# Loading the first three weight blocks of an eight-core encoder step in two halves each

## The chip, the cores and the metric

The kernel runs as one program on eight cores of one Trainium2 chip. Each core has a matrix engine (PE), a vector engine (DVE), a scalar engine (ACT), a general engine (POOL, which also issues DMAs through a queue of its own, q0 in the profile) and a sync engine (SP, which issues DMAs through q1). Sixteen DMA engines per core move the data of both queues. The metric is the device time in microseconds (us) of the slowest of the eight cores, as the median of several runs.

## The reference

The reference is one inference step of a two-layer streaming encoder with a model width of 1024. Its first layer is attention over a sliding window of 128 tokens, with 16 query heads and 4 key/value heads of 64 columns; its second layer is a chunked gated MLP. Each layer ends in a squared-ReLU MLP and a gated embedding. Only the start of the first layer matters here:

```python
n = rms_norm(h, g_mix[i])
qkv = h @ w_qkv                                     # h is the n of the caller
q = qkv[..., :N_HEADS * HEAD_DIM]...                # 1024 columns of queries
k = qkv[..., N_HEADS * HEAD_DIM:(N_HEADS + N_KV_HEADS) * HEAD_DIM]...   # 256 columns of keys
v = qkv[..., (N_HEADS + N_KV_HEADS) * HEAD_DIM:]...                     # 256 columns of values
q = rms_norm(q, q_g)
k = rms_norm(k, k_g)
```

The outputs are the hidden states of prompt and sample tokens, the last key and value rows, and the normalised rows of the open chunk.

## The kernel before

Each core takes half a prompt sequence (2048 tokens) and 128 sample tokens, in two stages of 1024 tokens; the sample tokens go with the second stage. Within a stage the tokens are worked on in groups: group 0 and group 1 of 512 tokens each, and in the second stage group 2 of 128. Activations lie transposed, with 128 of the 1024 model columns on the partitions and eight such chunks c = 0 to 7 beside each other (tile hT, and its normalised form nT in bf16).

The order of the work is one list, ORDER, which every engine's program walks through in turn and from which it issues its own share. Steps of the list that matter here:

- `sq`, `nm`, `rs`, `ap` of ("n0", group 0): ACT squares a chunk of hT as soon as it has arrived (L1259), PE adds it up over the partitions with a matrix of ones (L1012), ACT makes the reciprocal root (L1334, L1336), and DVE multiplies each chunk and writes nT (L1462), eight instructions.
- `kp`: 128 columns of keys against 512 tokens, eight matmuls (L1048), one per chunk c; there are two such steps for a group, then `vp`, one for each 128 tokens, which makes the 256 value columns (L1063).
- `qp`: 128 columns of queries, eight matmuls (L1048 too), eight such steps. Each is written in two parts of four matmuls.
- `hb`: the norm of the head columns of one such step: squares on ACT (L1259), a matmul (L1055), a reciprocal root on ACT (L1357, L1359), and the product on DVE (L1492 for keys, L1483 for queries).
- `psq` and `nm` of ("n0", group 1): the same sum of squares for group 1, but the squares are made by POOL (L1725) into two buffers in turn, so that POOL waits for PE to have read the one before. These steps are threaded among the `qp` steps of group 0.

Weights lie in DRAM as float32, in blocks of 128 partitions by 8 chunks by 512 columns, 16 KB for a partition in one piece. POOL's DMAs bring them to one of six buffers wr0 to wr5 and make them bf16 on the way; the profile gives sizes as written, 1024 KB for a block. Block `wkv` holds 256 key columns and then 256 value columns; `wq0` and `wq1` hold 512 query columns each. POOL waits for the first two chunks of x, and then issues wkv, wq0 and wq1 one behind the other (L1674). SP issues the eight chunks of x for group 0 at once (L1749, float32, 2 KB for a partition), waits until wq0 is complete and issues the tokens of the halo (L1755), waits until wq1 is complete and issues the eight chunks of x for group 1 (L1749 again). PE waits for a block's semaphore ahead of the first matmul that uses it.

Of the kernel before, what the change touches and what calls it, by code (L numbers as in the profile page):

```python
# [111 lines left out]
def small(gi):  # L112
    return gi in ("h", 2)
# [324 lines left out]
def weights_of(s):  # L438

    k, st = s[0], s[1]  # L440
    if k in ("kp", "vp"):
        return ["wkv"]
    if k == "qp":
        return ["wq%d" % (s[3] // 4)]
    if k == "wo":
        return ["wo%d" % (s[3] // 4)]
    if k == "w1":
        return ["%s%d%d" % ("c" if s[2] == 0 and s[4] and s[3] < 16 else "a", s[2], s[3] // 4)]
    if k == "w2":
        return ["b%d%d" % (s[2], s[3])]  # L450
    if k == "pg":
        return ["g%d%d" % (s[2], s[4] // 4)]
    if k == "pp":
        return ["p%d" % s[2]]
    if k == "vv":
        return ["v%d" % s[3]]
    if k == "uu":
        return ["u%d" % s[2]]
    if k == "wx":
        return ["x%d" % s[2]]  # L460
    return []
# [32 lines left out]
RAW = Count()  # L494
SG = Count()
WLAST = {}
WBLOCKS = []
WSLOT = {}
WGONE = {}
# [2 lines left out]
def place_weights():  # L502

    first, last = {}, {}
    for i, s in enumerate(ORDER):
        for name in weights_of(s):
            first.setdefault((name, s[1]), i)
            last[name, s[1]] = i
    WBLOCKS.extend(sorted(first, key=first.get))
    slots = [None] * NWB  # L510
    loads = [0] * NWB
    for block in WBLOCKS:
        i = min(range(NWB), key=lambda j: (-1, j) if slots[j] is None else (last[slots[j]], j))
# [7 lines left out]
def tabulate():  # L521
# [20 lines left out]
    for s in ORDER:  # L542
# [132 lines left out]
        for name in weights_of(s):  # L675
            WLAST[name, st] = job

# [6 lines left out]
def build_program():  # L684
# [42 lines left out]
    def sem(name):  # L727
        return es.enter_context(nc.semaphore(name))
# [110 lines left out]
    kvi = sem("kv_cleared")  # L839

    wl = [sem(f"w_loaded{i}") for i in range(NWB)]
    xl = [[sem(f"x_loaded{gi}_{c}") for c in range(8)] for gi in range(3)]
    ys = [[sem(f"y_stored{gi}_{c}") for c in range(8)] for gi in range(2)]
    ys2 = sem("y_stored2")
# [24 lines left out]
    def wview(name, st, a, b):  # L869
        return wring[WSLOT[name, st][0]][:, 0:a * b].rearrange("p (c f) -> p c f", c=a)  # L870
# [31 lines left out]
    def span(st, gi):  # L902
        return (0, 128) if gi == "h" else groups_of(st)[gi]
# [32 lines left out]
    def pe_program():  # L936
        pe = nc.tensor
        seen = set()

        def first(key):  # L940
            new = key not in seen
            seen.add(key)
            return new

        def weights(name, st, a, b):
            if first((name, st)):
                slot, value = WSLOT[name, st]
                pe.wait_ge(wl[slot], value)
            return wview(name, st, a, b)

        def bank(job):
            b, n = BANK[job]
            if n > 1:
                pe.wait_ge(ev[b], n - 1)
            return pb[b], full[b]
# [15 lines left out]
        for s in ORDER:  # L971
            k, st = s[0], s[1]
            if k == "nm":
                ph, gi = s[2:4]
                n = span(st, gi)[1]
                b, use = BANK["rs", st, ph, gi]
# [3 lines left out]
                if packed(ph, gi):  # L980
                    for c in range(8):
                        i = PSQ["psq", st, ph, gi, c // 4 * 4]
# [19 lines left out]
                if pooled(ph, gi):  # L1002
                    i = PSQ[("psq",) + sq[1:]]
# [9 lines left out]
            elif k == "nc":  # L1013
                _, _, gi = s
                t0, n = span(st, gi)
                out, _ = bank(s)
# [12 lines left out]
            elif k in ("kp", "qp"):  # L1029
                _, _, gi, c, half = s  # L1030
                t0, n = span(st, gi)
                w = weights(weights_of(s)[0], st, 8, 512)
                if half == 0:
                    out, done = bank(s[:4])
                else:
                    b, _ = BANK[s[:4]]
                    out, done = pb[b], full[b]
# [6 lines left out]
                for i, kc in todo:  # L1044
                    normed(st, "nh" if gi == "h" else "n0", gi, kc)
                    x = nTh[:, kc, :] if gi == "h" else nT[:, kc, t0:t0 + n]
                    f = f0 + 128 * i
# [3 lines left out]
            elif k == "hb":  # L1051
                n = head_cols(s[1:])
                out, _ = bank(s)
                pe.wait_ge(sqs, SQ[s])
                pe.matmul(out[:, 0:n], blk1[:], sqr[(RING[s] - 1) % 3][:, 0:n], start=True, stop=True).then_inc(stat, 1)  # L1055
            elif k == "vp":
                _, _, gi, t = s
                w = weights("wkv", st, 8, 512)
                out, done = bank(s)
                for kc in range(8):  # L1060
# [4 lines left out]
            elif k == "sc":  # L1065
                _, _, t, g, half = s
# [7 lines left out]
                out, done = bank(s)  # L1074
                pe.matmul(out[:], identb[:], bias4[:, pbi:pbi + 2, :].rearrange("p a b -> p (a b)").unsqueeze(1).to_broadcast([128, 2, 256]), start=True, stop=False)  # L1075
                for hl in range(2):
                    c = (g // 2) * 4 + 2 * half + hl
# [7 lines left out]
            elif k == "pv":  # L1085
                _, _, t, g = s
                out, done = bank(s)
# [3 lines left out]
                for hh in range(4):  # L1091
                    sc = ("sc", st, t, g, hh // 2)
                    evicted(sc)
                    slot, half = PU[sc]
# [4 lines left out]
            elif k == "ss":  # L1099
# [4 lines left out]
                out, done = bank(s)  # L1104
# [12 lines left out]
            elif k == "spv":  # L1117
                _, _, g = s
                out, done = bank(s)
# [3 lines left out]
                slot, half = PU["ss", st, g, 1]  # L1123
# [6 lines left out]
            elif k == "tr":  # L1130
# [4 lines left out]
                out, done = bank(s)  # L1135
# [5 lines left out]
            elif k == "wo":  # L1141
                _, _, gi, dc, half = s
                t0, n = span(st, gi)
                w = weights("wo%d" % (dc // 4), st, 8, 512)
                for t in tiles_of(t0, n):
                    evicted(("tr", st, t))
                if half == 0:
                    out, done = bank(s[:4])
                else:
                    b, _ = BANK[s[:4]]  # L1150
                    out, done = pb[b], full[b]
# [4 lines left out]
            elif k == "w1":  # L1156
                _, _, l, f, gi = s
                t0, n = span(st, gi)
                w = weights(weights_of(s)[0], st, 8, 512)
                out, done = bank(s)  # L1160
# [4 lines left out]
            elif k == "w2":  # L1165
                _, _, l, dc, gi = s
                t0, n = span(st, gi)
                w = weights("b%d%d" % (l, dc), st, 32, 128)
                out, done = bank(s)
# [6 lines left out]
            elif k == "pp":  # L1176
                _, _, l, gi, dc = s
# [4 lines left out]
                out, done = bank(s)  # L1182
# [4 lines left out]
            elif k == "pg":  # L1187
                _, _, l, gi, dc = s
                t0, n = span(st, gi)
                wg = weights("g%d%d" % (l, dc // 4), st, 8, 512)  # L1190
                out, done = bank(s)
                for i in range(4 if gi == 2 else 1):
                    f = (dc + i) % 4 * 128
# [7 lines left out]
            elif k == "vv":  # L1201
                _, _, gi, j, t = s
                w = weights("v%d" % j, st, 8, 384)
                out, done = bank(s)
# [10 lines left out]
            elif k == "uu":  # L1215
                _, _, g, j, gi = s
                t0, n = span(st, gi)
                w = weights("u%d" % g, st, 8, 384)
                out, done = bank(s)
# [3 lines left out]
            elif k == "sp":  # L1223
                _, _, g, j, gi = s
                t0, n = span(st, gi)
                out, done = bank(s)
# [7 lines left out]
            elif k == "wx":  # L1234
                _, _, dc, gi = s
                t0, n = span(st, gi)
                w = weights("x%d" % dc, st, 24, 128)
                out, done = bank(s)
# [402 lines left out]
    def pool_program():  # L1641
        pool = nc.gpsimd
# [12 lines left out]
        def load_p(st, l):  # L1655
            n = span_all(st)
            pool.dma_start(out=pT[:, :, 0:n], in_=pTd[l, :, :, st * TP:st * TP + n]).then_inc(pl, 16)

        def load_block(i):
            name, st = WBLOCKS[i]  # L1660
            src = source[name]
            gone = WGONE[name, st]
            if gone:
                b, _ = BANK[WLAST[gone]]
                pool.wait_ge(full[b], FULL[WLAST[gone]])
                if gone == ("p0", 0):
                    load_p(0, 1)
                elif gone == ("p0", 1):
                    load_p(1, 1)
            a, f = src.shape[1], src.shape[2]  # L1670
            if i == 0:
                for c in range(2):
                    pool.wait_ge(xl[0][c], 16)
            pool.dma_start(out=wview(name, st, a, f), in_=src).then_inc(wl[WSLOT[name, st][0]], 16)  # L1674

        for i in range(3):
            load_block(i)
        pool.dma_start(out=bias4[:], in_=cbias).then_inc(bl, 16)

        after = {("psq", 0, "n0", 1, 7): [3, 4, 5]}  # L1680
        for i in range(NWB, len(WBLOCKS)):
            job = WLAST[WGONE[WBLOCKS[i]]]

            if WBLOCKS[i] in (("wo0", 1), ("wo1", 1), ("a00", 1)):
                job = ("psq", 1, "n0", 1, 7)
            after.setdefault(job, []).append(i)
        for s in ORDER:
            if s[0] == "clear":
                st = s[1]
                if st:  # L1690
                    for gi in range(2):
                        b, _ = BANK["w2", st - 1, 1, 7, gi]
# [16 lines left out]
            elif s[0] == "psq":  # L1709
                _, st, ph, gi, c = s  # L1710
                n = span(st, gi)[1]
                i = PSQ[s]
# [13 lines left out]
            if s[0] == "sq" and s[4] > 0 and s in SU.at:  # L1726
                _, st, ph, gi, c = s
# [8 lines left out]
            for i in after.pop(job, []):  # L1736
                load_block(i)
                if i == NWB - 1:
                    load_p(0, 0)
# [71 lines left out]
    act_program()  # L1811
    dve_program()
    pe_program()
    es.close()
    return nc
# [116 lines left out]
```

## Time and profile before

| | |
|---|---|
| Time, median of 3 runs | 2015.65 us (2014.02 to 2016.72) |
| Profiled execution, its own time | 2014.72 us |
| Its span, slowest core (core 1) | 2013.1 us |
| Spans of the eight cores | 2008.5 to 2013.1 us |
| PE busy | 1934.8 us, 96% |
| DVE, ACT, POOL busy | 43%, 38%, 15% |
| Chain that ended last | PE 87%, DVE 5%, issue 3%, ACT 3%, DMA 1% |

The span goes from the first to the last instruction of a core; the device time has a little more around it. The chain that ended last is followed back from the last instruction, at each step to what released it, so its shares say which engine's work the end depends on. Windows below are in us from the start of the span. A DMA queue's row gives packets, MB as written, and the time that the packets took, as a share of sixteen engines' time in the window; with several packets in flight on an engine that share can pass 100%.

### The profile page before, as it was taken

Reading aid. Unit: us, or ns where it says so; the run is one execution under the profiler, and the core shown is the slowest. Engines: PE = TensorE matmul, PEld = TensorE weight load, DVE = VectorE, ACT = ScalarE, POOL = GpSimd, SP = SyncE. Lnnn points to the kernel's source line nnn. Section 1 sums busy time; section 2 is a strip of 40 time slices with the busy share of each in tenths; the row PEclk is TensorE's granted clock in tenths of the full one; section 3 lists DMA queues with packets and bytes.
Section 4 is the critical chain, followed back from the end, with each engine's and each line's share of the span. In section 5 each row is a group of like instructions: output and inputs, shape, how many; then the busy total and the mean of one; then the engine's idle time right before and its main releaser. Section 6 shows DMA issues by size and latency. Waiting matters only on the chain.

```text
span 2013.0 us, 34892 instructions; the slowest of 8 cores (2008.5 to 2013.1 us)
## 1 busy us (share of the span) xinstructions
PE 1934.8 (96%) x11764; PEld 997.0 (50%) x11764; DVE 869.8 (43%) x1732; ACT 758.3 (38%) x1541; POOL 299.7 (15%) x353
## 2 busy tenths in 40 slices
PE   6899999999999999998889999999999999999998
PEld 2554444446554444443455455545555545555544
DVE  2554421385562233117454443127756621343226
ACT  4774421263332333114676442115543322332113
POOL 2111102230001200113302110113100012000110
PEclk9899999999999999999999999999999999999999
DMA  8715573344434543428732455321653324434312
GB/s 190 131 28 100 99 126 65 57 74 79 79 65 74 100 79 69 84 53 219 122 59 39 80 99 106 63 48 34 121 111 64 64 53 79 84 63 72 66 22 95
DMA packets 40435, 166.78 MB, mean 83 GB/s; under 512 B 6328, under 2 KB 10936, under 8 KB 28728
## 3 DMA queue, kind: packets, MB, share of 16 engines
q0 software_dynamic: 23936, 137.44, 39.6%
q1 hardware_dynamic: 16328, 27.12, 4.4%
q8 instruction: 100, 1.64, 0.3%
q14 instruction: 71, 0.58, 0.1%
HBM read 290.96 MB, written 11.80 MB: 150 GB/s over the span
## 4 chain that ended last, share of the span: by engine, by line
PE 87%; DVE 5%; issue 3%; ACT 3%; DMA 1%; POOL 0%; DVEq 0%; SPq 0%; ACTq 0%; POOLq 0%
PE pb L1163 23%; PE pb L1174 23%; PE pb L1243 9%; PE pb L1221 8%; PE pb L1213 8%; PE pb L1199 4%; PE pb L1048 3%; PE pb L1153 3%; DVE nT L1462 1%; PE pb L1083 1%; PE pb L1075 1%; PE pb L1232 1%; DVE ad L1584 1%; PE pb L1185 1%; PE pb L1097 1%
## 5 line engine op out<-in xcount | busy, mean ns | idle before, releaser
L1163 PE MATMUL pb<-nT,wr 128*128 128x512 bf16 (+1 forms) x2560 | 480.5, 347 | 2.5 <-ACT rstd L1334 1.8
L1174 PE MATMUL pb<-arena,wr 128*128 128x512 bf16 (+1 forms) x2560 | 471.9, 347 | 0.0
L1174 PEld LDWEIGHTS pb<-arena,wr 128*128 128x128 bf16 x2560 | 229.1, 98 | 241.6
L1163 PEld LDWEIGHTS pb<-nT,wr 128*128 128x128 bf16 x2560 | 227.9, 98 | 238.7 <-issue 3.2
L1546 DVE TENSOR_TENSOR arena<-ad 128x512 bf16<-128x512 f32 x320 | 198.8, 639 | 302.8 <-ACT ad L1393 302.8
L1393 ACT ACTIVATE ad<-pb 128x512 f32<-128x512 f32 x320 | 163.5, 531 | 280.7 <-PE pb L1163 279.3
L1327 ACT ACTIVATE nT<-hT,cn_t 128x512 bf16<-128x512 f32 (+1 forms) x144 | 92.3, 647 | 351.6 <-DVE hT L1557 176.0
L1555 DVE TENSOR_TENSOR tp<-pb,rstd 128x512 f32<-128x512 f32 (+1 forms) x80 | 48.9, 611 | 340.8 <-PE pb L1174 340.6
L1221 PE MATMUL pb<-nT,wr 128*128 128x512 bf16 (+1 forms) x960 | 191.9, 347 | 0.0
L1213 PE MATMUL pb<-wr,nT 128*128 128x384 bf16 x1088 | 181.8, 330 | 3.0 <-ACT arena L1414 2.5
L1243 PE MATMUL pb<-arena,wr 128*128 128x512 bf16 (+1 forms) x960 | 178.8, 349 | 2.5 <-DVE tp L1632 2.1
L1259 ACT ACTIVATE sq<-hT 128x512 bf16<-128x512 f32 (+1 forms) x178 | 100.5, 567 | 190.7 <-DVE hT L1557 178.3
L1213 PEld LDWEIGHTS pb<-wr,nT 128*128 128x128 bf16 x1088 | 107.3, 99 | 76.7 <-issue 8.5
L1243 PEld LDWEIGHTS pb<-arena,wr 128*128 128x128 bf16 x960 | 86.1, 98 | 94.6 <-issue 5.2
L1199 PE MATMUL pb<-nT,wr 128*128 128x512 bf16 (+1 forms) x640 | 128.1, 347 | 0.0
L1674 POOL DMA_DIRECT2D wr<-w x72 | 39.4, 547 | 587.9 <-PE pb L1163 398.7
L1530 DVE TENSOR_TENSOR hT<-pb,hT 128x512 f32<-128x512 f32 (+1 forms) x80 | 48.6, 608 | 166.9 <-PE pb L1243 145.2
L1221 PEld LDWEIGHTS pb<-nT,wr 128*128 128x128 bf16 x960 | 83.2, 98 | 70.7
L1431 ACT ACTIVATE arena<-pb 128x512 bf16<-128x512 f32 (+1 forms) x120 | 63.5, 533 | 129.0 <-PE pb L1221 125.2
L1048 PE MATMUL pb<-nT,wr 128*128 128x512 bf16 (+1 forms) x400 | 91.8, 361 | 13.7 <-DVE nT L1462 5.4
L1604 DVE SCALAR_TENSOR_TENSOR tp<-arena 128x384 bf16<-128x384 bf16 x136 | 74.4, 563 | 68.8 <-ACT arena L1416 54.6
L1734 POOL TENSOR_TENSOR rstd<-rstd,sq 128x512 f32<-128x512 f32 (+1 forms) x66 | 67.8, 1027 | 236.4 <-ACT sq L1259 236.1
(162 smaller groups left out, 1757.0 us busy)
## 6 DMA issues: line engine op xcount, KB each, us to landing
wr<-w POOLq DMA_DIRECT2D x72, 1024.0 KB, 10.1
wr<-w_v POOLq DMA_DIRECT2D x16, 768.0 KB, 8.4
wr<-w_u POOLq DMA_DIRECT2D x16, 768.0 KB, 8.0
wr<-w_x POOLq DMA_DIRECT2D x16, 768.0 KB, 7.7
yT<-hT SPq DMA_DIRECT2D x34, 256.0 KB, 2.2
hT<-xT SPq DMA_DIRECT2D x32, 256.0 KB, 4.9
wr<-w_g POOLq DMA_DIRECT2D x8, 1024.0 KB, 10.1
wr<-w_q POOLq DMA_DIRECT2D x4, 1024.0 KB, 14.3
```

The source lines that it names most:

```text
L1048: ins = pe.matmul(out[:, i * n:(i + 1) * n], w[:, kc, f:f + 128], x, start=(kc == 0), stop=(kc == 7))
L1163: ins = pe.matmul(out[:, 0:n], w[:, kc, f % 4 * 128:(f % 4 + 1) * 128], nT[:, kc, t0:t0 + n], start=(kc == 0), stop=(kc == 7))
L1174: ins = pe.matmul(out[:, 0:n], w[:, f, :], hidg[gi][:, f, :], start=(i == 0), stop=(i == 31))
L1199: ins = pe.matmul(out[:, i * n:(i + 1) * n], wg[:, kc, f:f + 128], nT[:, kc, t0:t0 + n], start=(kc == 0), stop=(kc == 7))
L1213: ins = pe.matmul(out[:, 0:384], nT[:, kc, t * 128:(t + 1) * 128], w[:, kc, :], start=(kc == 0), stop=(kc == 7))
L1221: ins = pe.matmul(out[:, 0:n], w[:, kc, j * 128:(j + 1) * 128], nT[:, kc, t0:t0 + n], start=(kc == 0), stop=(kc == 7))
L1243: ins = pe.matmul(out[:, 0:n], w[:, f, :], prd[f // 3][:, f % 3, t0:t0 + n], start=(f == 0), stop=(f == 23))
L1259: act.activation(sqr[(i - 1) % 3][:, 0:n], src, AF.Square).then_inc(sqs, 1)
L1327: act.activation(nT[:, c, t0:t0 + n], hT[:, c, t0:t0 + n], AF.Copy, scale=cnt[:, g:g + 1]).then_inc(nas, 1)
L1393: act.activation(r[:, 0:n], pb[b][:, 0:n], AF.Relu).then_inc(ev[b], 1)
L1546: dve.tensor_tensor(hidg[gi][:, f, :], r[:, 0:n], r[:, 0:n], ALU.mult).then_inc(hids, 1)
L1604: dve.scalar_tensor_tensor(tph[SSQ[s] % 2][:, 0:384], x, 1.0, x, ALU.mult, ALU.mult, accum_out=ssq_t[:, t * 8 + j:t * 8 + j + 1]).then_inc ...
```

## The change

Each of the three blocks wkv, wq0 and wq1 of the first stage is loaded by two DMAs instead of one, the first for columns 0 to 255 of every chunk and the second for columns 256 to 511. In DRAM a partition's part of one such DMA is eight pieces of 1 KB, 2 KB apart, instead of one piece of 16 KB, and in the buffer eight pieces of 512 bytes. The first half gets a new semaphore; the second signals the block's old one. PE waits for the first half's semaphore ahead of every first use of a block, and for the old one only where columns of the second half are used: `vp`, and `qp` steps whose place in the block is 2 or 3. SP's two waits stay on the old semaphores.

```diff
+HALVED = ("wkv", "wq0", "wq1")
...
+    wh = [sem(f"first_half_loaded{i}") for i in range(len(HALVED))]
...
-        def weights(name, st, a, b):
+        def weights(name, st, a, b, half=1):
+            if st == 0 and name in HALVED:
+                if first((name, "half")):
+                    pe.wait_ge(wh[HALVED.index(name)], 16)
+                if half == 0:
+                    return wview(name, st, a, b)
             if first((name, st)):
                 slot, value = WSLOT[name, st]
                 pe.wait_ge(wl[slot], value)
...
-                w = weights(weights_of(s)[0], st, 8, 512)
+                w = weights(weights_of(s)[0], st, 8, 512, 0 if not small(gi) and c % 4 < 2 else 1)
...
+            if st == 0 and name in HALVED:
+                pool.dma_start(out=wview(name, st, a, f)[:, :, 0:256], in_=src[:, :, 0:256]).then_inc(wh[HALVED.index(name)], 16)
+                pool.dma_start(out=wview(name, st, a, f)[:, :, 256:512], in_=src[:, :, 256:512]).then_inc(wl[WSLOT[name, st][0]], 16)
+                return
             pool.dma_start(out=wview(name, st, a, f), in_=src).then_inc(wl[WSLOT[name, st][0]], 16)
```

POOL's row, at the very start of the program. Before, with x_loaded0_0 and x_loaded0_1 the semaphores of the first two chunks of x, and x_loaded1_0 that of the first chunk of group 1:

```order
L1674 DMA wr0<-w_kv 128x4096 [waits x_loaded0_0,x_loaded0_1]
L1674 DMA wr1<-w_q 128x4096
L1674 DMA wr2<-w_q 128x4096
L1678 DMA bias4<-cbias 128x768
L1694 MEMSET arena 128x4608
L1695 MEMSET arena 128x36
L1725 TENSOR_TENSOR tp<-hT 128x512 [waits x_loaded1_0]
```

And now, the same place on POOL (the lines of the file have moved on by a few):

```order
L1682 DMA wr0<-w_kv 128x8x256 [waits x_loaded0_0,x_loaded0_1]
L1683 DMA wr0<-w_kv 128x8x256
L1682 DMA wr1<-w_q 128x8x256
L1683 DMA wr1<-w_q 128x8x256
L1682 DMA wr2<-w_q 128x8x256
L1683 DMA wr2<-w_q 128x8x256
L1689 DMA bias4<-cbias 128x768
L1705 MEMSET arena 128x4608
```

Six DMAs stand where three stood, each with eight pieces for a partition, and everything behind them on POOL comes three issues later.

PE's row from the first keys to the first queries, before; w_loaded0 to w_loaded2 are the semaphores of wkv, wq0 and wq1, norm_applied counts the chunks of nT:

```order
L1048 MATMUL pb<-nT,wr 128x512 [waits w_loaded0,norm_applied]
L1048 MATMUL pb<-nT,wr 128x512 [waits norm_applied] x7
L1048 MATMUL pb<-nT,wr 128x512 x8
L1063 MATMUL pb<-wr,nT 128x256 x8
L1055 MATMUL pb<-sq,blk 128x512 [waits evicted3,square]
```

And now, with first_half_loaded0 the new semaphore of wkv's first half:

```order
L1055 MATMUL pb<-nT,wr 128x512 [waits first_half_loaded0,norm_applied]
L1055 MATMUL pb<-nT,wr 128x512 [waits norm_applied] x7
L1055 MATMUL pb<-nT,wr 128x512 x8
L1070 MATMUL pb<-wr,nT 128x256 [waits w_loaded0]
L1070 MATMUL pb<-wr,nT 128x256 x7
L1062 MATMUL pb<-sq,blk 128x512 [waits evicted3,square]
```

No matmul moved; the wait for the whole of wkv moved from the first matmul of the keys to the first of the values, sixteen matmuls later.

## Rows read from the trace of the kernel before

**Rows 1.** Spans and granted clock of the cores, core 1 being the slowest.
```profile
core 1: 2013.1 us, clock 0.988
core 2: 2008.5 us, clock 0.991
core 7: 2013.0 us, clock 0.989
```

**Rows 2.** The page: PE's busy time, and the chain that ended last by engine.
```profile
PE 1934.8 (96%) x11764; PEld 997.0 (50%) x11764; DVE 869.8 (43%) x1732; ACT 758.3 (38%) x1541; POOL 299.7 (15%) x353
...
PE 87%; DVE 5%; issue 3%; ACT 3%; DMA 1%; POOL 0%; DVEq 0%; SPq 0%; ACTq 0%; POOLq 0%
```

**Rows 3.** Chain of waits, core 1, 8 to 26 us: start, length, what.
```profile
8.24 11.69 DMA wr<-w_kv
19.93 0.24 issue
20.17 5.65 PE pb L1048 x16
```

**Rows 4.** Timeline, core 1: start, length, engine, line, operation, [idle before <- releaser].
```profile
9.19 0.63 ACT L1259 ACTIVATE sq<-hT 128x512 bf16<-128x512 f32 x1 [0.85 <-DMA hT<-xT]
...
10.50 3.98 POOL L1694 MEMSET arena<- 128x4608 bf16 x1
...
16.29 5.39 DVE L1462 SCALAR_TENSOR_TENSOR nT<-hT,cn_t,rstd 128x512 bf16<-128x512 f32 x8 [13.08 <-ACT rstd L1336]
...
25.66 1.04 PE L1063 MATMUL pb<-wr,nT 128*128 128x256 bf16 x8
...
28.59 3.09 DVE L1492 SCALAR_TENSOR_TENSOR arena<-pb,cn_t,ad 64x512 bf16<-64x512 f32 x4 [6.90 <-ACT ad L1359]
...
31.82 4.48 PE L1048 MATMUL pb<-nT,wr 128*128 128x512 bf16 x20 [0.54 <-DVE arena L1492]
```

**Rows 5.** Timeline, core 7, the same stretch.
```profile
16.13 0.63 ACT L1259 ACTIVATE sq<-hT 128x512 bf16<-128x512 f32 x1 [2.04 <-DMA hT<-xT]
...
19.10 5.39 DVE L1462 SCALAR_TENSOR_TENSOR nT<-hT,cn_t,rstd 128x512 bf16<-128x512 f32 x8 [15.81 <-ACT rstd L1336]
20.00 7.75 PE L1048 MATMUL pb<-nT,wr 128*128 128x512 bf16 x16 [2.51 <-DVE nT L1462]
...
27.59 1.04 PE L1063 MATMUL pb<-wr,nT 128*128 128x256 bf16 x8
```

**Rows 6.** DMA queue q0, core 1, windows 9.5:11, 11:12, 12:13, 13:20, 13:16: packets, MB, share.
```profile
q0 software_dynamic: 2, 0.02, 14.0%
...
q0 software_dynamic: 11, 0.09, 61.0%
...
q0 software_dynamic: 20, 0.16, 86.8%
...
q0 software_dynamic: 150, 1.10, 98.5%
...
q0 software_dynamic: 56, 0.46, 99.7%
```

**Rows 7.** Timeline, core 1: SP's issues that wait for wq0 and wq1.
```profile
26.32 0.33 SPq L1755 DMA_DIRECT2D arena<-xhT  x1
...
33.58 4.72 SPq L1749 DMA_DIRECT2D hT<-xT  x8
...
44.40 0.38 SPq L1761 DMA_DIRECT2D arena<-wsT  x1
```

**Rows 8.** Timeline, core 1: POOL's squares of group 1 and their matmuls.
```profile
36.37 2.17 POOL L1725 TENSOR_TENSOR tp<-hT 128x512 bf16<-128x512 f32 x2 [21.70 <-DMA hT<-xT]
41.10 0.59 PE L1012 MATMUL pb<-tp,ones_d 128*128 128x512 bf16 x2
...
46.61 2.04 POOL L1725 TENSOR_TENSOR tp<-hT 128x512 bf16<-128x512 f32 x2 [0.51 <-PE pb L1012]
```

**Rows 9.** DMA queue q1, core 1, windows 5:8, 8:9.5, 9.5:11, with only x under way.
```profile
q1 hardware_dynamic: 396, 0.73, 101.5%
...
q1 hardware_dynamic: 201, 0.37, 90.6%
...
q1 hardware_dynamic: 211, 0.38, 88.1%
```

**Rows 10.** DMA queue q0, core 1, window 1000.2:1001.2, pieces of 256 bytes read.
```profile
q0 software_dynamic: 586, 0.07, 114.8%
```

**Rows 11.** Groups of POOL by form: busy, mean ns of one.
```profile
L1706 POOL DMA_DIRECT2D arena<-cvv x4 | 3.0, 768 | 0.0
...
L1674 POOL DMA_DIRECT2D wr<-w_q x4 | 2.2, 552 | 6.4 <-PE pb L1174 6.4
```

## The prediction

> **What bounds the kernel now.** I read the cores' spans first, then the chain of waits over the first 60 us, then the timeline of the same stretch on two cores, and last the DMA queues in short windows. The spans show that two cores end together at 2013.1 and 2013.0 us while core 2 is 4.6 us ahead [rows 1], so a gain counts only as far as all late cores share it. The page says that PE is busy for 96% of the span, and that the chain lies on PE for 87% [rows 2]; the edit touches only the first 40 us, so what it can give is a part of PE's idle time there, and what it can take is whatever it delays.
>
> On core 1 the chain goes from the issue of wkv at 8.24 us through its 11.69 us to landing, and the sixteen key matmuls run from 20.17 us [rows 3]. But DVE writes the eight chunks of nT from 16.29 to 21.68 us, 0.67 us each [rows 4]. So the first matmul could start at 16.96, and the eighth not before 21.68: PE waits for wkv, and close behind that wait stands the norm. On core 7 the norm is already the later one: the last chunk of x is squared at 16.13 only, nT is written from 19.10 to 24.49, and the keys, released by DVE, begin at 20.00 and last 7.75 us [rows 5].
>
> The second thing that starts from these loads is group 1. SP issues its x only when wq1 is complete, at 33.58 [rows 7]; POOL squares it from 36.37; PE reads the first two squares at 41.10 and stands in that order whatever else is ready [rows 8].
>
> **The change part by part.** *The first half of wkv.* The weight queue had finished 2 + 11 + 20 = 33 packets by 13 us [rows 6]. From 13 to 20 it did 150, of which 16 are completion entries, so 134 of data, 19.1 a us. A block is 128 packets, one for a partition: all 128 would be through at 13 + 95/19.1 = 18.0, and the landing is at 19.93 [rows 3], 1.9 us later for the slowest engine. The bytes of one half correspond to 64 packets: 13 + 31/19.1 = 14.6, with the same 1.9 us it lands at 16.5, and about 0.7 us later with what is found below for dearer pieces. That is the time at which nT's first chunk is ready (16.96). The wait for the weights is thus gone within 0.3 us, and next late is the norm.
>
> *The keys, paced by the norm.* Core 7 shows what this looks like: from the end of nT (24.49) to the first value matmul (27.59) it takes 3.1 us [rows 5]. On core 1 that gives 21.68 + 3.1 = 24.8 for the values instead of 25.66 [rows 4], a gain of 0.9 us. Core 7 gains nothing from this part.
>
> *The end of x for group 0.* Packets of both queues share the sixteen engines. From 12 to 13 us the weight queue has 87% of their time with 20 packets [rows 6], each of them (13 to 16 us: 56 packets in 0.997 x 48 = 47.9 engine-us) 855 ns long. A late x packet stands behind such ones. Pieces a sixteenth as long let it pass sooner. On core 1 ACT's squares from 9.19 would follow without a gap and end at most 0.8 us earlier; on core 7 the last chunk's wait of 2.04 us [rows 5] could shrink. I take half of each, 0.4 and 1.0 us. The advance at the keys is then 1.3 us on core 1 and 1.0 on core 7.
>
> *The other new waits.* The values need all of wkv at 24.4; it lands at 19.93, with 13% more of its moving time and the issue at 21.4, and even with half more at 24.8. Queries 2 and 3 need wq0's second half, queries 4 and 5 wq1's first. SP's halo issue shows wq0 there at 26.32 [rows 7], and queries begin at 31.8 [rows 4]. These waits cost nothing; behind each stands PE's whole queue, but none is near being late.
>
> *POOL.* It issues six DMAs instead of three. One of a whole block takes 552 ns; the only one cut into several pieces for a partition (four, cvv) takes 768 [rows 11]. Bounds for eight pieces are 552 and, with the step of 216 ns for three more pieces continued over seven, 1056 ns; I take 850. The first half is issued 0.3 us later than the block was, and the six last 5.1 us instead of 1.7, so the clearing of the key tile ends at 14.5 + 3.4 = 17.9 [rows 4]. DVE writes keys into it from 28.59 [rows 4], and POOL then has nothing to do until 36.37 [rows 8]: hidden with 9 us to spare.
>
> *The price of the pieces.* This decides. Three blocks now move as 6144 pieces of 1 KB read, 512 bytes written, instead of 384 of 16 KB. Before, 16 KB take 855 ns, so 53 ns for 1 KB by bytes alone. The nearest rows: x moves as 2 KB pieces, 808 packets in three windows with 48.7 + 21.7 + 21.1 = 91.5 engine-us [rows 9], 113 ns each, or 127 if the 88 or so completion entries among them cost nothing: 57 to 64 ns for 1 KB, that is 7 to 19% more than now. On the far side, 256-byte pieces with the same conversion take 18.4 engine-us / 586 = 31 ns [rows 10]; if all of that were a cost for each piece whatever its size, 1 KB would take 53 + 31 = 84 ns, 58% more. Below the 53 there is 50 (the cheapest x window, 100 ns for 2 KB), a gain of 6%. I take 13%, the middle of the x rows, which are nearest in size.
>
> *What the price does.* wq1's data moves from about 10.7 us, where q0's first packets are, to 33.5, so 22.8 us. 13% of it is 3.0, with 0.3 for the issue 3.3 us of delay for SP's second wait, and so for all x of group 1. Its slack: POOL's second square ends at 38.54, PE wants it at 41.3 [rows 8], 2.8 us. The last chunk has landed at 44.40, when SP goes on [rows 7], and POOL wants it at 47.6, 3.2 us. So the first pair binds, and PE reads it 3.3 - 2.8 = 0.5 us later than before. The 1.3 us won at the keys is waited away there. Behind it the group's norm and values follow in the same chain.
>
> *Sum:* +0.5 us. On the profiled execution 2014.72 becomes 2015.2; its span of 2013.1 and the 1.6 around it are in that number. The median of the runs is 0.9 above it, so I state it as 2015.65 + 0.5 = 2016.2 us. A measurement of this kernel can tell about 0.2% from no change, which is 4.0 us; this is inside.
>
> **The rivals.**
> *Bytes alone decide (forecast's mechanism, price near 53 ns).* For it: x moved at 50 ns for 1 KB in one window. Against: 61 in another [rows 9]. Then the delay is 0.3 us, far inside the slack, and the 1.3 us stay: 2014.4 us.
>
> *The pieces are dear: slower.* One mechanism: each piece of wq1 has a fixed price, SP's wait for w_loaded2 ends late, x of group 1 is late, and PE stands at the first square of group 1. Its price is r x 22.8 + 0.3 - 2.8 us. It costs nothing up to r = 11%, passes 4.0 us at r = 29%, and at the bound of 58% is 10.7. For it: rows 10. Against it: the 256-byte pieces are smaller by four than these, and x's pieces show only a small part of such a price. In the middle between 29 and 58% the time is 2015.65 + 7.4 = 2023.1 us.
>
> *A fixed price for each DMA.* The mechanism here would be three more completions in wq1's way, and the rows bound it by what lies between the last packet and the landing of a block, 1.9 us [rows 3, 6]: 5.7 + 0.3 - 2.8 = +3.2, 2018.9 us. Against it, q0 is 98.5% busy from 13 to 20 us, across the end of wkv [rows 6], so a queued DMA hides it. The Trainium skill ("DMA: Bandwidth & Descriptors", Anatomy of one DMA) gives each DMA of this path about 2.0 us beside its bytes; an estimate from that page, if nothing hid it, would be 6.0 + 0.3 - 2.8 = +3.5 us.
>
> *More room for x.* All of the wait for late x goes, 0.8 on core 1 and 2.0 on core 7, the price of the pieces is nil, and the slowest core gains 0.9 + 0.8 = 1.7 to 2.0: 2013.8 us. For it speaks core 7's 2.04 us behind long packets; against it, that all late cores must have it.
>
> *The half comes no earlier,* because the two halves of a block run mixed. Then the first key waits as now and the delay at group 1 stays: +0.5 us again, with the keys at 20.2.
>
> **How the numbers follow.** Chances: forecast 0.40, with the mixed halves' 0.04 on top at the same time; bytes alone 0.26; dear pieces 0.18; price for each DMA 0.07; more room for x 0.05. Faster by over 0.2% needs 4 us, which none of these reaches; with what a median can be off I leave 0.03. Slower by over 0.2% is the dear pieces, 0.18, and 0.02 from the fixed price: 0.20. Within is 0.77. The range: below, 2013.3 takes in both gains with half a us of scatter; above, 2022.0 reaches into the dear pieces, r up to 39%, and leaves some 0.12 above and 0.05 below.
>
> **What would show it.** First key matmul near 17.0 us on core 1, released by DVE, not by a DMA: the half works. Value matmuls at about 24.4 (with x's 0.4). The time of q0's packets in 13:16 divided by their number: 60 ns by the forecast, 53 and 84 at the ends. SP's second x issue at 36.9: the price; at 33.9 the bytes alone; past 40 the dear pieces. PE's wait ahead of the first L1012 of group 1, released by POOL, about 1.8 us: the place where it is given back. The prediction is wrong if that wait is missing while q0's packets are dear, if PE's keys still wait for a DMA, or if anything past 60 us changes.

## The result and the profile after

The changed kernel is slower: the ratio of its time to the time before is 1.0027, with a 95% interval of 1.0017 to 1.0037, so 3.4 to 7.5 us, with 5.4 in the middle (0.0027 x 2015.3). The medians of 14 runs each are 2021.85 and 2015.32 us; they also hold disturbed runs, in which the cores of a die show a lower granted clock, and the ratio leaves these out. The profiled execution took 2019.61 us, its cores' spans are 2012.1 to 2018.4 us.

Where it went stands in the first 56 us. Each number is the median of the eight cores, in us from the start of a core's span; the readings are the starts of the instructions named.

| | before | after | shift |
|---|---|---|---|
| DVE writes the first chunk of nT | 17.1 | 16.8 | -0.3 |
| First key matmul | 20.05 | 17.95 | -2.1 |
| First value matmul | 25.96 | 26.18 | +0.2 |
| SP's issue behind wq0 | 26.36 | 29.04 | +2.7 |
| SP's issue behind wq1 (x of group 1) | 33.48 | 38.54 | +5.1 |
| POOL's first square of group 1 | 36.71 | 41.46 | +4.8 |
| First matmul on such a square | 41.39 | 42.64 | +1.2 |
| Reciprocal root of group 1 | 51.36 | 55.05 | +3.7 |
| First matmul of the output projection | 117.49 | 121.19 | +3.7 |

From the reciprocal root on the shift stays as it is: 3.7 us at the root and 3.7 at the output projection, 60 us later. The mean of the eight cores' spans is 2016.0 us after and 2011.9 before, as the mean of the runs: +4.1. Why the slowest core shows more than the mean is open.

The timeline of core 1 after the change, to hold against [rows 4, 7, 8]:

```profile
17.17 5.39 DVE L1469 SCALAR_TENSOR_TENSOR nT<-hT,cn_t,rstd 128x512 bf16<-128x512 f32 x8 [13.98 <-ACT rstd L1343]
18.07 8.64 PE L1055 MATMUL pb<-nT,wr 128*128 128x512 bf16 x16 [2.51 <-DVE nT L1469]
26.50 1.45 PE L1070 MATMUL pb<-wr,nT 128*128 128x256 bf16 x8
...
28.56 0.33 SPq L1766 DMA_DIRECT2D arena<-xhT  x1
...
38.72 3.63 SPq L1760 DMA_DIRECT2D hT<-xT  x8
42.26 2.04 POOL L1736 TENSOR_TENSOR tp<-hT 128x512 bf16<-128x512 f32 x2 [24.30 <-DMA hT<-xT]
43.45 0.38 PE L1019 MATMUL pb<-tp,ones_d 128*128 128x512 bf16 x1 [0.94 <-POOL tp L1736]
...
45.21 1.04 POOL L1736 TENSOR_TENSOR tp<-hT 128x512 bf16<-128x512 f32 x1 [0.91 <-DMA hT<-xT]
46.55 1.04 POOL L1736 TENSOR_TENSOR tp<-hT 128x512 bf16<-128x512 f32 x1 [0.30 <-DMA hT<-xT]
...
48.29 2.04 POOL L1736 TENSOR_TENSOR tp<-hT 128x512 bf16<-128x512 f32 x2 [0.70 <-DMA hT<-xT]
...
55.13 0.67 ACT L1341 ACTIVATE rstd<-pb,epsb 128x512 f32<-128x512 f32 x1
```

On this core the keys are released by DVE and not by a DMA, 2.1 us sooner than before, and then last 8.64 us instead of 5.65. The values begin at 26.50, where they began at 25.66. SP's issue for group 1 stands at 38.72 instead of 33.58, and POOL waits for x not only ahead of its first square but again ahead of its third, fourth and fifth, at 45.21, 46.55 and 48.29.

Six of the eight cores have their keys released by DVE. On the other two, cores 6 and 7, nT began early (16.7 and 16.3) and PE still waited for the first half of wkv, until 17.82 and 18.72. Core 7:

```profile
18.72 5.86 PE L1055 MATMUL pb<-nT,wr 128*128 128x512 bf16 x16 [4.04 <-DMA wr<-w_kv]
```

POOL's own part came as forecast: the clearing of the key tile begins at 13.81 and ends at 17.8, and a split DMA takes 873 ns:

```profile
L1682 POOL DMA_DIRECT2D wr<-w_q x2 | 1.7, 873 | 0.0
```

The weight queue of core 1 after, in the windows 13:20, 20:26, 26:33, and then 33:34 to 38:39 one by one (packets, MB as written, share of sixteen engines' time):

```profile
q0 software_dynamic: 2072, 1.05, 124.6%
...
q0 software_dynamic: 1895, 0.96, 131.5%
...
q0 software_dynamic: 1630, 0.87, 113.4%
...
q0 software_dynamic: 165, 0.09, 67.7%
...
q0 software_dynamic: 75, 0.04, 38.2%
...
q0 software_dynamic: 62, 0.04, 28.0%
...
q0 software_dynamic: 97, 0.06, 42.8%
...
q0 software_dynamic: 67, 0.05, 34.0%
...
q0 software_dynamic: 22, 0.02, 12.0%
```

From 13 to 20 us it moved 1.05 MB; before it was 1.10 [rows 6]. That is 5% less, but core 1 had moved the least of the eight before. The median of the cores is 1.02 MB against 1.17 in 13:20, 13% less, and 1.97 against 2.15 over 13:26, 9% less.

The larger part of the delay stands at the end. From the packets of the traces (median of the cores), half of the three blocks' bytes are through at 23.0 us against 21.7 before, 80% at 28.9 against 27.5, 90% at 31.6 against 29.2, and the last at 38.2 against 32.9. So the delay is 1.3 to 1.4 us up to four fifths of the bytes, and over 5 us at the end. In 34:36 the queue is at 28 to 38% of the share, against over 110% in the windows up to 33 us, and the tokens of the halo, in SP's queue, take another 37%. Behind 36 us the halo has little left, and the weight queue alone is at 43, 34 and 12%. SP's queue in 34:35 and in 36:37:

```profile
q1 hardware_dynamic: 35, 0.14, 37.1%
...
q1 hardware_dynamic: 13, 0.03, 9.0%
```

The reading that fits is that most engines are through and a few still have pieces. It is inferred from the shares, as the views give no row for one engine. The block's semaphore wants all sixteen, so wq1 is complete when the last of them is. Before, the same queue had little left after 33 us (33:40, core 1):

```profile
q0 software_dynamic: 58, 0.07, 5.5%
```

### The profile page after: what moved, and what is told of

Read it like the earlier page. It is cut to its first block, busy times and chain, and to the rows that moved or that the text cites. A ratio compares the mean times of both kernels' runs of the same rounds, so it can differ in the third digit from the quotient of the medians.

```text
span 2018.4 us, 34898 instructions; the slowest of 8 cores (2012.1 to 2018.4 us)
## 1 busy us (share of the span) xinstructions
PE 1937.8 (96%) x11764; PEld 999.4 (50%) x11764; DVE 868.8 (43%) x1732; ACT 758.8 (38%) x1541; POOL 303.5 (15%) x356
## 4 chain that ended last, share of the span: by engine, by line
PE 86%; DVE 5%; issue 3%; ACT 3%; DMA 2%; POOL 0%; DVEq 0%; SPq 0%; ACTq 0%; POOLq 0%
PE pb L1170 23%; PE pb L1181 23%; PE pb L1250 9%; PE pb L1228 8%; PE pb L1220 7%; PE pb L1206 4%; PE pb L1160 3%; PE pb L1055 3%; DVE nT L1469 1%; DMA wr<-w_q 1%; PE pb L1090 1%; PE pb L1082 1%; PE pb L1239 1%; PE pb L1192 1%; DVE ad L1591 1%
```

## The experiments

All stamps are medians of the eight cores, as in the table above. In the diffs `wl` and `wh` are the semaphores of the second and the first DMA of a block.

| | keys | values | wq1 complete | root, group 1 | ratio to before (95%) |
|---|---|---|---|---|---|
| before | 20.05 | 25.96 | 33.48 | 51.36 | |
| changed kernel | 17.95 | 26.18 | 38.54 | 55.05 | 1.0027 (1.0017 to 1.0037) |
| contig | 17.75 | 25.89 | 32.95 | 51.24 | 1.0007 (0.9998 to 1.0017) |
| chunks | 17.23 | 25.44 | 32.88 | 50.77 | 1.0002 (0.9992 to 1.0012) |
| dramcontig | 17.43 | 25.45 | 36.81 | 53.92 | one run, 2019.14 us |
| onlykv | 17.78 | 25.39 | 34.78 | 51.08 | 0.9990 (0.9963 to 1.0016) |
| quarters | 17.96 | 25.36 | 39.95 | 56.41 | 1.0022 (0.9987 to 1.0057) |
| spfirst | 17.70 | 25.69 | (first half 33.80) | 52.09 | 1.0005 (0.9995 to 1.0015) |
| wholewait | 21.27 | 27.05 | 37.84 | 54.61 | 1.0028 (1.0017 to 1.0039) |
| interleave | 17.67 | 23.92 | 33.17 | 49.68 | 0.9992 (0.9981 to 1.0002) |
| interleave_whole | 19.72 | 24.97 | 33.14 | 50.43 | one run, 2014.85 us |
| combined | 17.56 | 24.34 | (chunks 0 to 3 28.97) | 49.57 | 0.9993 (0.9983 to 1.0002) |

**The pieces or the number of DMAs: contig.** Six DMAs and all waits as in the changed kernel, but each moves one 8 KB piece for a partition.

```diff
-w_q = din("w_q", [2, 128, 8, 512])
+w_q = din("w_q", [2, 128, 2, 8, 256])      # w_kv alike; columns 0 to 255 of all chunks first
-pool.dma_start(out=wview(name, st, a, f)[:, :, 0:256], in_=src[:, :, 0:256]).then_inc(wh...)
+pool.dma_start(out=wring[slot][:, 0:2048], in_=src[:, 0]).then_inc(wh...)
+# the second DMA alike, matmuls read their columns from the new places
```

> Two halves of 256 columns for each block as in the changed kernel, with the same semaphores and waits, but wkv, wq0 and wq1 lie half-major in DRAM and in the buffer, so each of the six DMAs moves one piece of 8 KB for a partition. Theory (small pieces make the slowest engine's share late): SP's wait for wq1 ends near 33.5 to 34.5 us as before and not at 38.5; keys still begin near 18.0, group 1's reciprocal root is at 50.5 to 51.5 (before 51.4, changed kernel 55.1), time 0 to 1.5 us under before. Rival (three more DMAs and completions cost it): wq1 at 37 to 38.5, root at 54 to 55, time +3 to +5 us.

wq1 was complete at 32.95 and the root stood at 51.24. The number of DMAs and of their completions costs nothing at wq1; the delay is gone with the small pieces. But the time is not under before either, where the theory had 0 to 1.5 us: the keys begin 2.3 us sooner, and the values where they did.

**The same without another layout: chunks.** The first DMA brings chunks 0 to 3 with all columns, the second chunks 4 to 7.

```diff
-...[:, :, 0:256], in_=src[:, :, 0:256]
+...[:, 0:4, :], in_=src[:, 0:4, :]
-...[:, :, 256:512], in_=src[:, :, 256:512]
+...[:, 4:8, :], in_=src[:, 4:8, :]
```

> Each block in two DMAs by chunks (0 to 3, then 4 to 7, all 512 columns), 8 KB pieces, layout of the kernel before; PE waits for the first DMA ahead of a step's first four matmuls and for the second ahead of its last four. Theory of small pieces: wq1 complete at 33.5 to 34.5, keys from about 18 with the fifth waiting until wkv is there (20 to 21), root of group 1 at 51 to 51.5, time within 1 us of before. Rival of the number of DMAs: wq1 at 37 to 38.5, time +3 to +5 us.

wq1 at 32.88, root at 50.77, time as before. This kernel on core 1, DVE, keys, values and SP's issue behind wq1:

```profile
16.25 5.39 DVE L1469 SCALAR_TENSOR_TENSOR nT<-hT,cn_t,rstd 128x512 bf16<-128x512 f32 x8 [13.07 <-ACT rstd L1343]
17.15 8.64 PE L1055 MATMUL pb<-nT,wr 128*128 128x512 bf16 x16 [2.51 <-DVE nT L1469]
25.58 1.32 PE L1070 MATMUL pb<-wr,nT 128*128 128x256 bf16 x8
...
32.80 6.22 SPq L1760 DMA_DIRECT2D hT<-xT  x8
```

The expectation had the fifth matmul wait for the second DMA; the whole run of sixteen is exactly as long as in the changed kernel, so no such wait is seen beside DVE's pace (nT's fifth chunk is there at 19.6).

**Which side of the transfer: dramcontig.** The DRAM side as in contig, the buffer as in the changed kernel.

```diff
-pool.dma_start(out=wview(...)[:, :, 0:256], in_=src[:, :, 0:256])
+pool.dma_start(out=wview(...)[:, :, 0:256], in_=src[:, 0])     # src half-major, 8 KB in one piece
```

> As the changed kernel, but with the halves of the three blocks contiguous in DRAM (8 KB for a partition and DMA); in the buffer the pieces of 512 bytes stay. In the second stage the three blocks come in two halves as well, off the path. Theory 1 (the cut into small pieces counts, on whichever side it is): wq1 complete at 38 to 39, as in the changed kernel. Theory 2 (it is the 2 KB stride of the reads in DRAM): wq1 at 33 to 34, root of group 1 near 51.

wq1 at 36.81, 3.3 us later than before where the changed kernel is 5.1. So the smaller part of the delay, 1.7 us, goes with the stride of the reads, and the larger stays with the 512-byte pieces of the buffer. Neither theory stated this division, and it rests on one profiled run.

**A third of it: onlykv.**

```diff
-HALVED = ("wkv", "wq0", "wq1")
+HALVED = ("wkv",)
```

> Only wkv in column halves, wq0 and wq1 whole. Theory of small pieces: a third of the delay, wq1 at 34.5 to 35.5, root of group 1 at 51 to 52.5, time 0 to +1.5 us against before. Rival (the delay comes from mixing small pieces with SP's x traffic at the start, so from wkv alone): wq1 at 37 to 38.5, time +4.

wq1 at 34.78, 1.3 us of delay for one block of the three, root at 51.08, no later than before. A delay of 1.3 us at wq1 costs nothing at the root here, where the values also begin 0.6 us sooner.

**Twice as many pieces: quarters.**

```diff
+for i in range(4):                    # each with its own semaphore
+    pool.dma_start(out=wview(...)[:, :, 128*i:128*i+128], in_=src[:, :, 128*i:128*i+128])
```

> Each block in four DMAs of 128 columns: 16 pieces of 512 bytes read and 256 written for a partition in place of 8 of 1 KB read; PE and SP wait for both quarters where the changed kernel waits for a half. Theory of small pieces, with a price for each piece: the delay of wq1 against before (5.1 us for twice 8 pieces) at least doubles, wq1 at 43 us or later, time +9 us or more against before. Rival (price by bytes and by the number of DMAs, which chunks and contig already speak against): wq1 near 39 to 41, time +5 to +7.

wq1 at 39.95: 6.5 us of delay and not ten. A theory by which each piece has a fixed price falls with this, and the rival's numbers (39 to 41) hold, though its reason, the number of DMAs, was refused by contig. The queue of core 1 looks different, too, in 13:20 and in 33:40:

```profile
q0 software_dynamic: 3858, 0.97, 152.1%
...
q0 software_dynamic: 2097, 0.67, 90.1%
```

By the median of the cores the queue moves 0.99 MB in 13:20, where the changed kernel moves 1.02 and the kernel before 1.17; in 20:26 it moves 0.72, against 0.96 and 0.99. In 33:40 this queue alone has core 1's engines at 90%, with 0.67 MB. So with 256-byte writes the whole queue is slower, and with 512-byte writes it is mostly its end that is late. Why the end is late is open. The time of this kernel, with an interval from 0.9987 to 1.0057, is told apart neither from before nor from the changed kernel.

**Whether it goes through SP's wait: spfirst.**

```diff
-sp.wait_ge(wl[WSLOT["wq1", 0][0]], 16)
+sp.wait_ge(wh[HALVED.index("wq1")], 16)
```

> The changed kernel, but SP issues x of group 1 when the first half of wq1 is complete and not the second. Theory that the loss passes through SP's wait: x issued about 35 us, root of group 1 at 51.5 to 53, so 2 to 3.5 us of the loss come back, time +0 to +2 us against before. Rival (x is late because the engines are still full of pieces, not because of when it is issued): x lands as late as in the changed kernel, root near 55, time +4 us.

x was issued at 33.80 instead of 38.54, and the root came at 52.09, 3.0 us sooner than in the changed kernel. The time is 1.0005 of before. Most of the loss passes through this one wait, as forecast. The rival has a part in it too: x was issued only 0.3 us later than before, and POOL's first square still came 3.2 us later (39.91 against 36.71), so x itself took longer to land while the rest of wq1 was under way.

**What the half waits give: wholewait.** The six DMAs stay; PE waits for both halves ahead of a block's first use.

```diff
-w = weights(weights_of(s)[0], st, 8, 512, 0 if not small(gi) and c % 4 < 2 else 1)
+w = weights(weights_of(s)[0], st, 8, 512)
```

> The six DMAs of the changed kernel, but PE waits for both halves ahead of the first use of each block: the cost of the split without what the half waits give. Theory that the keys' lead is waited away at group 1: keys from 21 to 22 instead of 18, values 26 to 27 (changed kernel 26.2), root of group 1 at 55 as in the changed kernel within 0.5 us, time +4 to +5.5 us. Rival (the lead still counts): root 2 us later than the changed kernel, near 57, time +6 to +7.

The keys began 3.3 us later than in the changed kernel, the values 0.9 later, the root at 54.61 against 55.05, and the ratio is 1.0028 against 1.0027. The early keys are worth nothing that these runs can show in this place. wq1 was complete 0.7 us sooner in this profiled run, which may be why the root is not later.

**Why early keys give no early values: interleave.** Chunk halves, and the two key steps in turn.

```diff
-for c in [("kp", st, gi, p) for p in range(2)]:
-    out.append(([c + (0,), c + (1,)], 8 * n))
+out.append(([c + (0,) for c in keys], 8 * n))      # chunks 0 to 3 of both
+out.append(([c + (1,) for c in keys], 8 * n))      # chunks 4 to 7 of both
```

> The chunk halves (8 KB pieces), and in the first stage the two key steps are written in turn: four matmuls of each with chunks 0 to 3, then four of each with chunks 4 to 7. Theory (an early load gives nothing because the first eight key matmuls are paced by nT, 0.67 us each, and the other eight stand behind them): values begin at 24.0 to 24.9 (chunks 25.4, before 26.0), root of group 1 at 49.5 to 50.3, time 0.5 to 2 us under before. Rival (PE's slow first matmuls, or group 1's x, set it anyway): values earlier but root within 0.4 us of 50.8, time as before.

Core 1 of this kernel:

```profile
17.69 5.88 PE L1059 MATMUL pb<-nT,wr 128*128 128x512 bf16 x16 [2.50 <-DVE nT L1473]
23.40 1.04 PE L1074 MATMUL pb<-wr,nT 128*128 128x256 bf16 x8
```

The same sixteen matmuls from nearly the same start last 5.88 us where they lasted 8.64. Core 1 is one of the two shortest; by the table's medians it is 6.25 us from the first key to the first value instead of 8.23. The values begin at 23.92, 2.0 us under before. The root is at 49.68. Two things are in the 2.8 us of core 1. One is the order: only five matmuls are left when DVE has written nT's last chunk, where it was nine. The other is PE's pace, and core 2 of the same run parts them, as its matmuls stayed at the slow pace of 0.43 us up to the last one:

```profile
17.98 7.18 PE L1059 MATMUL pb<-nT,wr 128*128 128x512 bf16 x16 [2.51 <-DVE nT L1473]
```

From 8.64 to 7.18 is the order, and from 7.18 to 5.88 the pace.

**Its control: interleave_whole.** The kernel before, with only the order of the key steps changed.

> The kernel before with its whole blocks, and only the key steps written in turn. Theory: keys start at 20 when wkv is there, most of nT is ready, the order changes nothing: values at 25.5 to 26.2, root at 51 to 51.8. Rival (the order alone gives it): values near 24.5.

Values at 24.97 and root at 50.43: with the order alone the values come 1.0 us sooner, which the theory had denied. The keys began 0.3 us sooner in this one run, so 0.7 to 1.0 us are the order's. The early first half gives another 1.05 on top, about half of the 2.0 us.

**Together: combined.** interleave, with SP's second wait on wq1's first DMA.

> interleave, and SP issues x of group 1 when wq1's chunks 0 to 3 are complete. Theory: x issued near 30 us, all its squares early, root of group 1 at 49 to 50, set by the keys' chain alone; time 1 to 2.5 us under before. Rival (wq1's second half now shares the engines with x and holds up the queries): root 51 or later, no gain.

x issued at 28.97, root at 49.57, 0.1 us from interleave: once the lateness of wq1 is gone, the keys' chain sets the root, and an earlier x adds nothing. Output projection at 115.46, 2.0 us under before. The ratio to before is 0.9993 (0.9983 to 1.0002), median 2013.96 against 2015.63 us: its interval lies wholly under the changed kernel's. It is better than the kernel before by the stamps, but by its time that is not proved.

## Why the prediction was right and where it missed

The sign and the way were right: the delay at wq1, passed on by SP's wait to the squares of group 1, though not to the first pair, as forecast. The size was not. 0.5 us was forecast and 5.4 measured, above the bound of 4.0 us that I had called telling and inside the stated range. The terms that missed most are the price of the pieces, taken too low, and the slack behind it, taken too large. The steps in their order:

*The first half arrives in time.* Right on six cores, released by DVE. 17.0 was forecast for the first key matmul; on core 1 it is 18.07, as nT began 0.9 us later there than before, and PE starts 0.9 us after DVE and not the 0.67 taken (core 7 before has 0.90, [rows 5]). On cores 6 and 7 PE still waited for the DMA, one of the signs that I had named for being wrong; even so core 7's values came 3.2 us sooner than before (24.42 against 27.59).

*The keys, paced by the norm.* Missed. A lead of 0.9 us at the values was forecast, and core 1's values came 0.8 us late. The 3.1 us from the end of nT to the first value matmul, read from core 7 [rows 5], was 3.9 on core 1 (17.17 + 5.39 = 22.56 to 26.50). The rows of PE alone show what is in it, here 22:23 and 24:25 to 27:28 on core 1 after (PE's busy time and its matmuls, the granted clock, then the DMA engines' share and GB/s):

```profile
22.00:23.00 1.00, 0.88 (x2) 1.00 1.37 161
...
24.00:25.00 1.00, 1.00 (x4) 1.00 1.29 159
25.00:26.00 1.00, 1.00 (x3) 1.00 1.32 163
26.00:27.00 1.00, 1.00 (x5) 1.00 1.24 150
27.00:28.00 1.00, 1.00 (x8) 1.00 1.17 133
```

On this core the key matmuls, of 512 columns, start 0.43 us apart where they stand back to back, the pace of 1.2 GHz, and so to the last of the sixteen. The column of the granted clock shows 1.00 throughout, but the trace has no record of the clock ahead of 27.34 us here, nor ahead of 24.33 in the kernel before, and the column prints 1.00 where it has none. Where the record begins the matmuls go over to the pace of 2.4 GHz: in the kernel before among the keys, from 0.43 to 0.22 us, and here only among the values, whose 256 columns go from 0.21 to 0.11 us. In the kernel before, core 1's PE ran its keys from 20.17 without a gap, and was at the fast pace in 25:26:

```profile
24.00:25.00 1.00, 1.00 (x5) 1.00 0.87 147
25.00:26.00 1.00, 1.00 (x8) 1.00 1.27 205
```

The 0.8 us that the 3.1 lacked are this pace. Behind nT's last chunk PE has nine matmuls. Core 7 before ran the last four of the nine at the fast pace of 0.22 us, and core 1 after ran all nine at 0.43: four times 0.21 is 0.84. The early start did not bring the fast pace sooner: by the median of the cores it came at 26.0 us, at 25.1 before, and at 26.1 in wholewait, whose keys began 3.3 us later and ran without gaps. In interleave, where PE had gaps only up to its fourth key matmul, it came at 22.9. So what an early start wins went back, in matmuls at half pace behind DVE. That gaps are what holds the pace down is argued from these four runs; none of them changes the gaps alone.

*The end of x for group 0.* Half right. Cores 6 and 7 had been late with x, and their nT began at 18.8 and 19.1; now it begins at 16.7 and 16.3. But core 1's moved from 16.3 to 17.2. The median over the cores gained 0.3 us, with 0.4 and 1.0 forecast.

*The other new waits and POOL.* Right. 850 ns were taken for a split DMA, 873 measured; the key tile was clear at 17.8, 17.9 forecast. No wait for a second half stood on the path.

*The price of the pieces.* With the slack, this is the term that missed. 13% was taken; from the delay of wq1 it is (5.06 - 0.3)/22.8 = 21%, between the forecast and the point of 29% that I had named for the dear pieces. The bounds of -6 and 58% held it. What was wrong in kind: I priced the average piece, and read from the x rows [rows 9] what a piece costs there. For the average that was not bad, as the rate fell by 13% in 13:20 and by 9% over 13:26 (median of the cores). But up to four fifths of the bytes this had cost only 1.4 us, and wq1 was late by the end of the queue. A completion is the time of the slowest engine, and the 1.9 us between the average and the landing that stood in my own working [rows 3, 6] should have been allowed to grow. The sign that I had named for the price, the time of q0's packets in 13:16, does not part the prices: they took 65 ns each on core 1, 60 forecast, but with more than one in flight on an engine.

*The slack.* Missed. 2.8 us were counted for the first pair of squares, 3.2 for the last chunk. With 5.06 us of delay the root moved by 3.7, so 1.4 us were there; onlykv, with 1.3 us of delay and no loss, agrees. PE waits for POOL at the first square, 0.94 us there on core 1, where 1.8 us were forecast; but the first matmul on a square moved by only 1.2 us and the root by 3.7, so it was not the first pair that bound. POOL waited for x again at its third, fourth and fifth square: I had spread the landings evenly over 36.4 to 44.4, and eight DMAs that share the engines land closer to their common end.

*The sum.* Put right, it is the delay of 5.1 less the slack of 1.4, 3.7 us at the root, with no lead left over. The mean of the cores' spans shows 4.1 and the slowest core's time 5.4 with an interval from 3.4. What makes the slowest core's share larger than the mean is open. That the time fell inside the range is in part luck: with the price as measured, my own formula gives 5.1 - 2.8 = 2.3 us; the other 3.1 are the missing slack and the open part, and neither was in the range's working.

*The rivals.* Bytes alone (2014.4) fell, and so did more room for x (2013.8), as nT moved by 0.3 us, and the mixed halves, as six cores' keys no longer wait for a DMA. The fixed price for each DMA fell with contig: three more DMAs, and wq1 complete 0.5 us sooner than before. The Trainium skill's 2 us for each DMA ("DMA: Bandwidth & Descriptors", Anatomy of one DMA) did not show where DMAs stand queued behind each other, as the rows had said. The dear pieces were the nearest in mechanism, and I had given them 0.18; 2021.1 us, the 2015.65 with the measured ratio, is between them and the forecast. The same page of the Trainium skill (Why small descriptors are slow) puts the cost of small packets in a few cycles and 32 bytes for each, from which I work out 12% for 1 KB, as an estimate. The queue's rate agrees, 13% lower in 13:20 and 9% over 13:26; the late end of the queue was 3 to 4 us on top.

## What to carry to other kernels

Cut a load in halves so that each half is still one long piece for a partition: along the dimension that lies outermost in memory (chunks here, not columns), or laid out in halves. Here both cuts brought the keys forward alike, and only the one into short pieces made what was queued behind it late. Before pricing the cut, find who waits for the last of the queued loads: here the gain was at the first block and the price was paid two blocks later, by another engine's wait. And an early start pays only if the work that then begins can run on; here a new order of the consumers, in which each piece that arrives feeds two of them, brought the values forward by 2.0 us.

## What the runs showed of the hardware that I had not expected

- Pieces of 1 KB read and 512 bytes written lower the queue's rate by 13% in 13:20 (1.02 against 1.17 MB, median of the cores) and by 3% in 20:26 (0.96 against 0.99), and complete 22.8 us of loads 5.1 us late, 1.4 us of which are there when four fifths of the bytes are through. Pieces of half that size (quarters) lower it by 15% and 27%, and complete 6.5 us late: the two costs do not grow together.
- With contiguous reads and 512-byte writes 3.3 of the 5.1 us stay (dramcontig, one run).
- Six 8 KB-piece DMAs in a queue are as fast as three of 16 KB: wq1 complete at 32.9 to 33.2 against 33.5.
- PE's pace doubles once in this stretch, from 0.43 to 0.22 us for a matmul of 512 columns and from 0.21 to 0.11 for one of 256. On core 1 this comes at 24.3 us before, 27.3 in the changed kernel and 21.2 in interleave, where the trace's record of the granted clock begins; the windows' column reads 1.00 ahead of it as well.
- It does not come at the same time on the eight cores of one run: from 22.4 to 26.7 us before, from 23.2 to 28.1 in the changed kernel.
